# Rounded three-product matmuls replaced by plain 32-bit ones in a two-layer encoder step, with expert weights loaded earlier

## The chip, the cores and the metric

The kernel runs on one NeuronCore of a Trainium2 chip. TensorE multiplies matrices into PSUM (an instruction that loads the weights, LDWEIGHTS, and one that streams the moving operand, MATMUL). VectorE (DVE), ScalarE (ACT) and GpSimd (POOL) do the elementwise work, and SyncE (SP) issues most of the transfers. Each engine works through its own instructions in order, and waits on semaphores for the others. The metric is the device time of one execution in microseconds (us); lower is better.

## The reference

Two layers of a streaming encoder, on 512 prompt frames and 64 new frames of a running stream (576 rows in all, D_MODEL = 1024). All arrays are float32.

```python
# layer 0: forgetting attention (FoX) and stick-breaking (SB), 8 heads of 64 each
z = h @ w_in                                   # 1024 -> 3*512 + 8 + 3*512
qa, ka, va, f_logit, qb, kb, vb = split(z)
logf = log_sigmoid(f_logit + b_f);  cum = cumsum(logf)
p = softmax(where(visible, qa @ ka.T / 8 + cum_q - cum_k, -1e30));  oa = p @ va
zb = qb @ kb.T / 8                             # SB: weights from a reversed running sum
a = exp(log_sigmoid(zb) + later_sum(log_sigmoid(-zb)));  ob = a @ vb
y = concat(oa, ob) @ w_out                     # 1024 -> 1024
# layer 1: latent attention (MLA), 16 heads, its own w_out 1024 -> 1024
# in both layers:
x = layer_norm(alpha * x + y)
# mixture: top-1 of 4 groups, top-2 of its 8 experts, SwiGLU with hidden width 256
x = layer_norm(alpha * x + moe(x))
```

The outputs are the two streams' rows and the new cache rows (keys, values, log gates, latents).

## The kernel before, in words

**Stages.** For each layer: attention with its projections (`attend`), then one block that holds the output projection, the routing and the mixture (`MixOut` and `mixture`), then `combine`, which adds the experts' rows and normalises. In layer 1 `combine` of layer 0 also makes the latents. Engines meet at the end of each block.

**Layer 0's attention.** The 16 heads go as 8 pairs: pairs 0 to 3 are stick-breaking (SB), pairs 4 to 7 forgetting (FoX). A pair has 10 units (2 heads x 5 row tiles, the last of 64 rows). On TensorE a unit is scores (L632, L634), the turning of the probabilities (L644), and every second unit the products with the values (L657). Pair p + 1 is projected between the units of pair p: `AB_AFTER` says after which unit each half step goes (q0 ahead of the units, q1 after unit 0, k0 after 2, k1 after 3, kt after 4, v0 after 5, v1 after 7, vt after 8). A half step is 4 slices of 128 features, times two halves of 288 rows. Pair 0 is projected ahead of all units, after the products of the forget gate (`Gates.products`), and pair 7 projects nothing. kt and vt turn keys and values back for the stores.

**Rounded products.** Each of these products is `split_matmul`: both operands stand as a rounded half (`hi`) and the rest (`lo`), both read as F32R, and three matmuls make hi x hi, hi x lo and lo x hi. `split_hi` is a ScalarE copy that rounds, `split_lo` a VectorE subtraction:

```python
nc.tensor.matmul(dst, r32(ah), r32(bh), start=first, stop=False)
nc.tensor.matmul(dst, r32(ah), r32(bl), start=False, stop=False)
return nc.tensor.matmul(dst, r32(al), r32(bh), start=False, stop=last)
```

The input rows are split once at the start. The weights of each pair are split as `splits` says: after unit 1 the value weight of the next pair, after unit 4 the query weight and after unit 8 the key weight of the pair after it. In the last unit this stands ahead of the copy of the mixed values (`finish`, L936). In VectorE's list of pair 0's projection the splits stand among the copies (`first_copies`). SP's load of the next weight (`load_w`) waits for the split that reads the old one.

**The output projection.** `MixOut.tensor` runs 5 row tiles; a tile is 16 products (2 halves of 512 columns x 8 slices), in turn with the logits and the turning of earlier tiles. The weights lie in `w_gu[0]` and `w_gu[1]`, loaded during attention. ScalarE and VectorE split the mixed rows (`copy_mix`, per tile) and the weights (16 slices) into rooms of their own (`mix_rooms`), which lie where expert weights come later.

**The mixture.** 32 blocks of 64 rows, one expert each. Gate and up weights (2048 KB) and down weights (1024 KB) have six rooms each (DEEP = 6), filled by SP in order. The loads of the first six experts are issued in `MixOut.sync`: experts 0 and 1's gate and up weights once the weights are split, most of the rest when the output projection is done (`y_ready`), the last when the logits are. From expert 6 on SP waits for the block that frees the room. GpSimd gathers each block's rows (L1683) and scatters its results (L1694). TensorE's up products are L1745, its turning of the gathered rows L1735.

Other plain 32-bit matmuls of the kernel (scores, latents, experts) are not touched; L590 is one of them, in layer 1's projections.

## Time and profile before

| | |
|---|---|
| median of 3 runs | 1491.33 us (1490.42 to 1494.95) |
| the profiled execution | 1488.06 us, its span 1486.2 us |
| TensorE busy (matmuls; weight loads) | 1200.4 us (81%); 829.6 us (56%) |
| VectorE, ScalarE, GpSimd busy | 675.6 us (45%); 434.9 us (29%); 238.0 us (16%) |
| HBM read, written | 275.91 MB, 29.29 MB |

The span is what the trace shows from the first to the last event; the rest of the execution's time lies around it. The share of busy time is a mean over stages with different limits, so it says little about one change. In the timeline a row is a start, a duration, the engine, the source line, the operation and what it writes and reads, with the number of equal instructions in a row (x8) and, in brackets, how long the engine had been idle before it and what ended that. Matmuls are pipelined: their pace is the distance of two starts, not the duration. L199, L200 and L201 are the three matmuls of `split_matmul`, L189 and L193 the two splits. PEclk is the granted TensorE clock, with 1.00 for 2.4 GHz.

### The profile page before, as it was taken

The page shows a single profiled execution, that of the slowest core. Times are in us where ns is not written, and L with a number is a line of the kernel's source. Part 1 is how long each engine was busy: PE and PEld are TensorE (multiplying, and loading weights), DVE is VectorE, ACT ScalarE, POOL GpSimd, SP SyncE. Part 2 cuts the span into 40 slices and gives each one's busy share as a digit, 9 for nine tenths or more (in the row PEclk, how much of TensorE's full clock was granted, in tenths as well). Part 3 has the DMA queues.
Part 4 walks back from the last instruction along what each step waited for, and adds up shares of the span by engine and source line. Part 5 has one row for each costly group of instructions (what it writes and reads, how often), then busy time and mean ns, then how long its engine had stood idle before and what let it go on. Part 6 is the DMA issues. An engine that isn't in the chain of part 4 may idle for free. (4 is left out here: it accounts for less than half of the span.)

```text
span 1486.2 us, 24147 instructions
## 1 busy us (share of the span) xinstructions
PE 1200.4 (81%) x8148; PEld 829.6 (56%) x8148; DVE 675.6 (45%) x1855; ACT 434.9 (29%) x985; POOL 238.0 (16%) x370
## 2 busy tenths in 40 slices
PE   6887888996994998778479699999799499777750
PEld 4766677774873554434245567676587355444420
DVE  4455664444563442222164355556656345222217
ACT  3455664335200211101022144444621021101102
POOL 1111112222012222111100000000001223112116
PEclk9999999998995999999779899999999599999985
DMA  4222123422539999999560210000033999999945
GB/s 164 75 62 72 30 95 103 160 61 77 213 142 368 376 360 380 379 373 398 189 221 1 92 70 15 29 16 15 29 133 135 366 374 355 358 378 388 394 191 189
DMA packets 61382, 290.80 MB, mean 196 GB/s; under 512 B 12689, under 2 KB 23121, under 8 KB 44257
## 3 DMA queue, kind: packets, MB, share of 16 engines
q1 hardware_dynamic: 49408, 265.90, 48.5%
q0 software_dynamic: 10560, 18.90, 4.0%
q10 hardware_dynamic: 1312, 4.72, 0.8%
q8 instruction: 56, 0.92, 0.3%
q14 instruction: 46, 0.37, 0.1%
HBM read 275.91 MB, written 29.29 MB: 205 GB/s over the span
## 5 line engine op out<-in xcount | busy, mean ns | idle before, releaser
L1745 PE MATMUL psum<-w_gu,moe_xgT 128*64 128x256 f32 x1968 | 259.8, 408 | 71.9 <-DMA w_gu<-in_w_gate_up 54.4
L1745 PEld LDWEIGHTS psum<-w_gu,moe_xgT 128*64 128x64 f32 x1968 | 153.8, 145 | 162.3 <-issue 115.2
L199 PE MATMUL psum<-x_hi,ab_w_hi 128*128 128x288 f32 x384 | 125.5, 327 | 7.4 <-ACT ab_k_tok L723 4.7
L1792 ACT ACTIVATE moe_silu<-psum 64x256 f32<-64x256 f32 x64 | 24.2, 378 | 338.8 <-PE psum L1745 294.1
L1816 DVE COPY moe_xgT<-psum 128x512 f32<-128x512 f32 x64 | 44.3, 692 | 164.1 <-PE psum L1735 163.2
L201 PE MATMUL psum<-x_hi,ab_w_lo 128*128 128x288 f32 x384 | 115.4, 301 | 0.0
L200 PE MATMUL psum<-x_lo,ab_w_hi 128*128 128x288 f32 x384 | 115.4, 300 | 0.0
L1694 POOL DMA_INDIRECT y_d<-mix,moe_slots x60 | 55.5, 925 | 363.5 <-DVE mix L1829 357.5
L1762 PE MATMUL psum<-w_dn,moe_hidT 128*64 128x512 f32 x352 | 85.1, 604 | 2.2 <-issue 2.2
L1824 DVE COPY moe_hidT<-psum 128x128 f32<-128x128 f32 x64 | 18.7, 292 | 144.3 <-PE psum L1753 142.8
L199 PEld LDWEIGHTS psum<-x_hi,ab_w_hi 128*128 128x128 f32 x384 | 74.3, 193 | 13.5 <-issue 11.8
L1797 ACT ACTIVATE mix<-psum 64x512 f32<-64x512 f32 x64 | 37.7, 589 | 134.8 <-PE psum L1762 134.8
L200 PEld LDWEIGHTS psum<-x_lo,ab_w_hi 128*128 128x128 f32 x384 | 74.1, 193 | 3.8 <-issue 2.4
L201 PEld LDWEIGHTS psum<-x_hi,ab_w_lo 128*128 128x128 f32 x384 | 73.7, 192 | 0.0
L199 PE MATMUL psum<-mix_w_hi,mix_mix_hi 128*128 128x512 f32 (+1 forms) x160 | 65.0, 406 | 9.7 <-DVE mix_w_lo L193 9.7
L1829 DVE COPY mix<-psum 64x512 f32<-64x512 f32 x64 | 44.4, 694 | 52.4 <-PE psum L1762 52.4
L632 PE MATMUL psum<-ab_kT,ab_q 128*128 128x128 f32 (+4 forms) x160 | 64.5, 510 | 4.2 <-DVE cum_tok L361 2.5
L780 ACT ACTIVATE mla_probs<-mla_score,mla_small 128x128 f32<-128x128 f32 (+4 forms) x80 | 48.3, 603 | 58.0 <-DVE mla_small L901 57.0
L201 PE MATMUL psum<-mix_w_hi,mix_mix_lo 128*128 128x512 f32 (+1 forms) x160 | 63.5, 397 | 0.0
L200 PE MATMUL psum<-mix_w_lo,mix_mix_hi 128*128 128x512 f32 (+1 forms) x160 | 63.5, 397 | 0.0
L1683 POOL DMA_INDIRECT mix<-x_d,moe_tokens x54 | 51.0, 945 | 61.0 <-issue 58.7
L632 PE MATMUL psum<-mla_kh,mla_q 96*128 96x128 f32 (+4 forms) x160 | 59.7, 479 | 0.9 <-DVE mla_q L872 0.9
(307 smaller groups left out, 2182.3 us busy)
## 6 DMA issues: line engine op xcount, KB each, us to landing
w_gu<-in_w_gate_up SPq DMA_DIRECT2D x54, 2048.0 KB, 34.9
w_dn<-in_w_down SPq DMA_DIRECT2D x44, 1024.0 KB, 36.8
xT<-in_w_down SPq DMA_DIRECT2D x20, 1024.0 KB, 40.1
w_gu<-in_w_gate_up SPq DMA_DIRECT2D x10, 1536.0 KB, 40.6
w_gu<-in_w_out SPq DMA_DIRECT2D x4, 2048.0 KB, 8.5
combine_ys<-y_d SPq DMA_DIRECT2D x16, 512.0 KB, 8.2
xT<-in_w_gate_up SPq DMA_DIRECT2D x10, 512.0 KB, 42.8
xT<-cum_d SPq DMA_DIRECT2D x8, 544.0 KB, 6.8
```

Source lines behind the costliest of these rows:

```text
L199: nc.tensor.matmul(dst, r32(ah), r32(bh), start=first, stop=False)
L200: nc.tensor.matmul(dst, r32(ah), r32(bl), start=False, stop=False)
L201: return nc.tensor.matmul(dst, r32(al), r32(bh), start=False, stop=last)
L632: last = nc.tensor.matmul(slot(u)[0:rows, 0:min(width, BANK)], q, key[:, 0:min(width, BANK)], start=True, stop=True)
L780: nc.scalar.activation(at_unit(probs, u)[0:rows], at_unit(score, u)[0:rows], ACT.Exp, scale=-1.0, bias=small[0:rows, u % NT, 0:1], accum_o ...
L1683: pool.indirect_dma_start(out=xg[n], out_offset=None, in_=k.x_d[:, :], in_offset=bass.IndirectOffsetOnAxis(ap=idx, axis=0), bounds_check=T ...
L1694: pool.indirect_dma_start(out=k.y_d[:, :], out_offset=bass.IndirectOffsetOnAxis(ap=idx, axis=0), in_=yo[n], in_offset=None, bounds_check=2 ...
L1745: last = nc.tensor.matmul(gu(s)[h * CB:(h + 1) * CB, 0:EH], xgT[:, s, j, :], gate_up_tile(k.w_gu[n], j)[:, h * EH:(h + 1) * EH], start=(j ...
L1762: last = nc.tensor.matmul(y(s)[h * CB:(h + 1) * CB, :], hidT[:, s, j, :], w_dn[n][:, j, h * BANK:(h + 1) * BANK], start=(j == 0), stop=(j ...
L1797: nc.scalar.activation(yo[n][:, 0:BANK], y(s)[0:CB, :], ACT.Copy).then_inc(y_act, 1)
L1816: nc.vector.tensor_copy(xgT[:, s, :, :].rearrange("p j q -> p (j q)"), xtr(s)).then_inc(xgT_ready, 1)
L1829: nc.vector.tensor_copy(yo[n][:, BANK:D], y(s)[CB:P, :]).then_inc(y_dve, 1)
```

## The change

All products of `split_matmul` become one plain float32 matmul on the operands as they are. The splits, their rooms and their semaphores go. What waited for a split now waits for the load of the weight or for the product that reads it: in layer 0 a projection waits for its weight's load, and the load of the next weight waits for the product before. On SP's queue the value weight's load moves behind the key store. The rows of the input get a tile of their own (`x_in_t`). The logarithms of the forget gate move behind the first query copy.

In the output projection the products read the mixed rows and `w_gu[0]`, `w_gu[1]` directly. So these two rooms are free only when the projection is done, and the others at its start: the gate and up weights of experts 2 to 4 and the down weights of experts 0 to 3 are issued at once, those of experts 0 and 1 when the projection is done. The gains and the router's weights move into the sixth room.

```diff
-def split_hi(nc, hi, a):
-    return nc.scalar.activation(r32(hi), a, ACT.Copy)
-def split_lo(nc, lo, a, hi):
-    return nc.vector.tensor_tensor(r32(lo), a, hi, ALU.subtract)
-def split_matmul(nc, dst, a, b, first, last):
...
 # Gates
-            sp.dma_start(k.xT[:, 4 * b:4 * b + 4, 0:T], k.x_t[:, 4 * b:4 * b + 4, :]).then_inc(self.xt_in[b], 16)
+            sp.dma_start(k.x_in_t[:, 4 * b:4 * b + 4, :], k.x_t[:, 4 * b:4 * b + 4, :]).then_inc(self.xt_in[b], 16)
...
-        pe.wait_ge(self.x_lo_done, J)
...
 # attend, SP
-                    hold(sp, passed, (s[f"lo{n}"], p))
+                    hold(sp, passed, (s["projected"], STEPS * (p - 1) + (1, 2, 4)[n]))
                     sp.dma_start(wp[n][:].rearrange("p j n -> p (j n)"), row(k.w_ab, p * 3 + n)).then_inc(s[f"w{n}_in"], 16)
...
-                    for n in range(3):
+                    for n in range(2):
                         if not last_w:
                             load_w(p + 2, n)
                     store(p + 1, 1 - par, kind, 0)
+                    if not last_w:
+                        load_w(p + 2, 2)
                     store(p + 1, 1 - par, kind, 1)
...
-                    for n in range(3):
-                        load_w(1, n)
+                    load_w(1, 0)
+                    load_w(1, 1)
                     store(0, 0, "sb", 0)
+                    load_w(1, 2)
                     gates.store(sp)
...
 # attend, TensorE
-                        banks_free(p, (0, 1, 3)[n], (s[f"lo{n}"], p + 1))
+                        banks_free(p, (0, 1, 3)[n], (s[f"w{n}_in"], 16 * (p + 1)))
...
-                            last = split_matmul(nc, halves[:, b, :], (w_hi[(par + n) % 2][:, j, :], w_lo[(par + n) % 2][:, j, :]),
-                                                (k.x_hi[:, j, at], k.x_lo[:, j, at]),
-                                                j == 0, j == J - 1)
+                            last = nc.tensor.matmul(halves[:, b, :], wp[n][:, j, :], k.x_in_t[:, j, at], start=(j == 0), stop=(j == J - 1))
...
-            def first_copies(split, copy_out, gates_part):
-
-                if not mla:
-                    split(0, 0, 0)
-                    split(0, 0, 1)
-                    gates_part()
+            def first_copies(copy_out, gates_part):
+
                 for step in copied:
                     copy_out(0, 0, step)
-                    if not mla:
-                        {"q1": lambda: split(0, 0, 2), "k1": lambda: split(1, 1, 0), "v1": lambda: split(1, 1, 1)}.get(step, lambda: None)()
+                    if step == "q1":
+                        gates_part()
...
-                        splits(split, p, par, u)
...
 # MixOut
-        small = room["small"][:, :, :].rearrange("p j n -> p (j n)")
+        small = k.w_gu[5][0].rearrange("p j n -> p (j n)")
...
-        sp.wait_ge(self.w_lo_done, 2 * J)
+        for n in range(3):
+            prefetch_gate_up(k, sp, layer, [n + 2])
+            prefetch_down(k, sp, layer, [n])
+        prefetch_down(k, sp, layer, [3])
+
+        sp.wait_ge(self.y_ready, NT)
         prefetch_gate_up(k, sp, layer, [0, 1])
-
-        sp.wait_ge(self.y_ready, NT)
-        for n in range(3):
-            prefetch_down(k, sp, layer, [n])
-            prefetch_gate_up(k, sp, layer, [n + 2])
-        prefetch_down(k, sp, layer, [3])
...
-            if first == 0:
-                pe.wait_ge(self.mixT_act, t + 1)
-                pe.wait_ge(self.mixT_dve, t + 1)
-                if t >= 2:
-                    pe.wait_ge(self.y_read, t - 1)
+            if first == 0 and t >= 2:
+                pe.wait_ge(self.y_read, t - 1)
...
-                if t == 0:
-                    pe.wait_ge(self.w_lo_done, n + 1)
-                part = lambda a: a[:, t % 2, j, 0:ROWS[t]]
-                done = split_matmul(nc, self.y(t)[0:ROWS[t], h * BANK:(h + 1) * BANK], (part(self.mix_hi), part(self.mix_lo)),
-                                    (self.w_hi[h][:, j, :], self.w_lo[h][:, j, :]), j == 0, j == J - 1)
+                if t == 0 and j == 0:
+                    pe.wait_ge(k.w_out_in[self.layer][h], 16)
+                done = nc.tensor.matmul(self.y(t)[0:ROWS[t], h * BANK:(h + 1) * BANK], self.mixT[:, j, t * P:t * P + ROWS[t]],
+                                        self.w[h][:, j, :], start=(j == 0), stop=(j == J - 1))
...
 # mixer_out_and_mixture: the rooms w_hi, w_lo, mix_hi, mix_lo go
```

## Rows read from the trace of the kernel before

**Rows 1.** Windows: busy us of PE, PEld, DVE, ACT, POOL; PEclk; DMA share; GB/s.
```profile
82.00:118.00 36.00, 30.27 (x231) 26.06 (x230) 19.92 (x37) 21.66 (x50) 4.72 (x16) 0.95 0.22 68
190.00:345.00 155.00, 137.87 (x1045) 115.93 (x1046) 74.76 (x206) 71.36 (x169) 31.66 (x77) 0.99 0.29 96
371.00:400.00 29.00, 29.00 (x134) 24.27 (x135) 19.55 (x30) 9.08 (x15) 1.72 (x2) 0.94 0.74 280
470.00:700.00 230.00, 197.27 (x1472) 109.65 (x1473) 74.09 (x193) 32.75 (x62) 50.14 (x54) 0.96 1.01 372
```

**Rows 2.** Groups by line and form: busy us, mean ns, idle before and releasers.
```profile
L189 ACT ACTIVATE ab_w_hi<-w_k 128x1024 fp32r<-128x1024 f32 x8 | 8.4, 1047 | 0.0
```

**Rows 3.** Timeline of TensorE, rounded products of 288 and of 512 columns.
```profile
313.40 0.29 PE L200 MATMUL psum<-x_lo,ab_w_hi 128*128 128x288 f32 x1
...
316.33 0.30 PE L201 MATMUL psum<-x_hi,ab_w_lo 128*128 128x288 f32 x1
...
430.16 0.39 PE L201 MATMUL psum<-mix_w_hi,mix_mix_lo 128*64 128x512 f32 x1
...
434.98 0.39 PE L201 MATMUL psum<-mix_w_hi,mix_mix_lo 128*64 128x512 f32 x1
```

**Rows 4.** Timeline of TensorE, plain products of layer 1, and what follows each.
```profile
848.82 4.14 PE L590 MATMUL psum<-mla_wq,mla_cqT 128*128 128x192 f32 x24 [0.52 <-DMA mla_wq<-in_w_uq]
852.79 0.27 PE L644 MATMUL psum<-ident,mla_probs 128*128 128x128 f32 x1
...
857.33 3.60 PE L590 MATMUL psum<-mla_ckvT,mla_wkv 128*128 128x512 f32 x8
860.76 0.38 PE L644 MATMUL psum<-ident,mla_probs 128*128 128x128 f32 x2
```

**Rows 5.** Groups of TensorE in layer 0's attention that waited.
```profile
L199 PE MATMUL psum<-x_hi,ab_w_hi 128*128 128x288 f32 x384 | 125.5, 327 | 7.4 <-ACT ab_k_tok L723 4.7 <-DVE ab_k_tok L881 1.6 <-DVE ab_q L879 1.0
L644 PE MATMUL psum<-ident,w_gu 128*128 128x128 f32 x160 | 28.9, 279 | 15.9 <-issue 5.3 <-ACT w_gu L777 5.0 <-DVE w_gu L930 3.1
L632 PE MATMUL psum<-ab_kT,ab_q 128*64 128x512 f32 x32 | 16.6, 601 | 1.7 <-DVE ab_score L920 1.7
L657 PE MATMUL psum<-ab_probsT,ab_v_all 128*64 128x64 f32 x160 | 6.9, 237 | 10.7 <-DVE mix L936 9.6 <-issue 1.1
L632 PE MATMUL psum<-ab_kT,ab_q 128*128 128x128 f32 x32 | 6.4, 329 | 2.5 <-DVE cum_tok L361 2.5
L570 PE MATMUL psum<-ident,ab_vT 128*128 128x128 f32 x32 | 5.3, 290 | 9.3 <-ACT ab_vT L723 8.5 <-DVE ab_vT L882 0.8
```

**Rows 6.** Timeline of VectorE, ahead of pair 0 and at its end.
```profile
46.56 1.23 DVE L193 TENSOR_TENSOR ab_w_lo<-w_k,ab_w_hi 128x1024 fp32r<-128x1024 f32 x1 [1.02 <-ACT ab_w_hi L189]
...
91.50 1.23 DVE L193 TENSOR_TENSOR ab_w_lo<-w_k,ab_w_hi 128x1024 fp32r<-128x1024 f32 x1 [1.37 <-ACT ab_w_hi L189]
92.64 0.28 DVE L936 COPY mix<-psum 128x128 f32 x1
```

**Rows 7.** Timeline of TensorE, the first output-projection product of each layer.
```profile
370.90 0.77 PE L199 MATMUL psum<-mix_w_hi,mix_mix_hi 128*128 128x512 f32 x1 [4.87 <-DVE mix_w_lo L193]
...
1077.51 0.77 PE L199 MATMUL psum<-mix_w_hi,mix_mix_hi 128*128 128x512 f32 x1 [4.88 <-DVE mix_w_lo L193]
```

**Rows 8.** Window at the start of layer 1's output projection, columns as in rows 1.
```profile
1075.00:1080.00 5.00, 2.49 (x6) 2.04 (x7) 5.00 (x8) 5.00 (x11) 0.00 (x0) 0.50 0.63 213
```

**Rows 9.** Timeline of SP: first load after layer 0's projection, first reload.
```profile
435.40 0.33 SPq L1050 DMA_DIRECT2D w_dn<-in_w_down  x1
...
477.86 0.33 SPq L1038 DMA_DIRECT2D w_gu<-in_w_gate_up  x1
```

**Rows 10.** Timeline of all engines: the first gather and the first use.
```profile
461.77 1.20 POOL L1683 DMA_INDIRECT mix<-x_d,moe_tokens  x1 [21.75 <-issue]
...
469.79 1.08 PE L1735 MATMUL psum<-ident,mix 64*128 64x64 f32 x8 [9.96 <-DMA mix<-x_d,moe_tokens]
```

**Rows 11.** All gathers (L1683): time from issue to landing.
```profile
DMA to landing us min/median/max: 5.3/10.3/12.8
```

**Rows 12.** Transfers by source: number, KB each, median us to landing.
```profile
w_gu<-in_w_out SPq DMA_DIRECT2D x4, 2048.0 KB, 8.5
```

## Prediction before the change was run

> **What bounds the kernel now.** I read the windows by stage first. In the attention of layer 0, TensorE is busy for 30.27 of 36 us within a pair of stick-breaking heads and for 137.87 of the 155 us that hold most of the forgetting heads, while VectorE and ScalarE are busy for about half; the out-projection keeps TensorE busy without a gap (29.00 of 29 us). In the mixture the DMA share is 1.01 at 372 GB/s [rows 1]. So layer 0 up to the mixture is paced by TensorE with some waits, and the mixture by its weight stream. The second view is the groups by line, for the price of a split [rows 2] and for what TensorE waited for, summed by form [rows 5]. The third is TensorE's timeline, for the pace of a rounded pass and of a plain pass [rows 3, 4]. The last views, round the out-projection and the start of the mixture, tell whether earlier weights would be used earlier [rows 7 to 11]. The reader is to see that the sum turns on one ratio: what two plain passes take against three rounded ones.
>
> **The price of a product.** In a run without gaps the 23 records of rounded passes over 288 columns start 0.133 us apart (313.40 to 316.33 is 22 steps), so three passes, one product, take 0.400 us. Over 512 columns 21 steps take 4.82 us, 0.2295 each, 0.689 a product [rows 3]. A plain 32-bit product appears as two records: 24 records over 192 columns take 3.97 us, 0.165 each; 8 over 512 columns take 3.43 us, 0.429 each [rows 4]. So the plain product over 512 columns takes 0.858 us, read directly. Over 288 columns no row stands: scaled by columns from the row of 512 it is 0.483, from that of 192 it is 0.496; I take the line through both, 0.488. The change adds 0.088 us to each of 384 projection products (8 pairs, three tensors, 8 slices, two halves), 33.8 us (32 to 37 by the two scalings), and 0.169 us to each of 80 products of an out-projection, 13.5 us a layer.
>
> The Trainium skill ("FP8 and Floating Point Precision", section TensorE Precision Notes) says that true FP32 goes through the array in four passes, the products of high and low halves. By that a product would take four times the rounded pass, 0.533 and 0.918 us, and the additions would be 51 us and 18.4 us a layer. The trace gives 0.858 where the rule gives 0.918, so it bears out the direction and not the full size.
>
> **Layer 0, the pairs.** Pairs 0 to 6 each project the next pair among their own units: 48 products, +4.2 us each, +29.6 us for seven. TensorE works in order, so this adds to the end except where it already waited.
> - The split of the second key weight lies on VectorE ahead of the last copies of a pair: VectorE starts it at 91.50 for 1.23 us, after ScalarE's half of some 1.05 us, and the last product with the values waits for the copy behind it [rows 2, 6]. Six pairs have this wait, 9.6 us together; the two pairs without the split wait 0.55 each (1.1 together) [rows 5]. Without the splits the six should fall to 0.55: 9.6 - 3.3 = -6.3 us.
> - In the four stick-breaking pairs TensorE waits 5.0 us together for the first probabilities, just after the first half of the query product. That half is 0.70 us longer and the chain before the probabilities does not depend on it, so I take 2.8 us as hidden. The wait for the transposed values, 8.5 us in four, follows the last half of the value product and hides four times 0.70, 2.8. The wait of the last scores, 1.7 in four, hides 1.7 [rows 5].
> - The other splits (three on each engine per pair, 1.23 and 1.05 us) cost nothing now outside these places, by the half-idle engines; I count no gain for them.
>
> Before the first pair 48 products add 4.2 us. Its first scores wait 2.5 us for copies that lie behind a split of 1.23 us at 46.56 [rows 5, 6]; I take back 1.3 there, and 0.6 of the 1.6 us that the value product waits behind another split [rows 5]: +2.3. The gate logarithms move behind the first query copy; they lie under the key product, 7.8 us of TensorE. Sum for layer 0: 29.6 - 6.3 - 2.8 - 2.8 - 1.7 + 2.3 = **+18.3**. High end, with nothing hidden but the six waits: 29.6 + 4.2 - 6.3 = 27.5. Low end, if one more split of 1.23 us per stick-breaking pair was in the way (4.9) and a third of the 4.7 us hides that the value product waits for ScalarE's copy of the keys [rows 5]: 11.8.
>
> The loads of the projection weights now wait for the product that reads the old ones, no longer for a split. The query weight is issued after the second half of its product and needed after five more half products, of 8 x 0.488 = 3.9 us each; a load of four times its size lands in 8.5 us [rows 12], so it is covered. On SP's queue the key store stands ahead of the value weight's load, and the value store behind it waits for a later step anyway. The gate stores now stand behind a wait for the first value product; what reads them comes four pairs later. On GpSimd's queue nothing is moved.
>
> **The out-projections, each layer.** The products add 13.5. The first one now waits 4.87 us for splits, 4.88 in layer 1 [rows 7]; without them it can follow the other engines' start, which I put 0.8 us behind attention's last product (an estimate): -4.0. In that wait the granted clock falls to 0.50, the lower of its two levels, and stays there to 1080, so that 2.5 us of products ran at half pace [rows 7, 8]; with no such wait I take that loss back, -1.3 (bounds 0 and -1.3). TensorE ends the stage 8.2 us later. The second half of the output weights lands 8.5 us after its issue [rows 12], and eight products of 0.858 stand ahead of it: about even. The 10 MB that SP now issues at once go behind these loads and the stage's parameters in its queue; ScalarE's stores of x share the engines with them, and are read only by the gathers, tens of us later.
>
> **The mixture.** Before, SP starts the bulk of the expert weights at 435.40, when the stage ends. The six rooms hold 18 MB (of 1024 KB), of which 14 come then. At 372 GB/s that takes 39 us, so they are in at about 475. SP's next load waits for the first block to free its room, at 477.86 [rows 9]. Earlier loads therefore fill rooms that were full in time: the stream after the first freed room starts with the first block, not with the stage. What is gained is the gather of the first block: issued at 461.77 into full queues, its rows are used at 469.79, 8.0 us later, while the shortest landing of all gathers is 5.3 [rows 10, 11]. With the rooms full beforehand I take -2.7 (bounds 0, and -5.4 if it falls by as much again), and -1.0 for what is left in the queues at 477.86 (bounds 0 and -2.5). From there 78 MB per layer go at the same rate. Per layer 8.2 - 2.7 - 1.0 = +4.5, for two **+9.0**, with ends of 0.6 and 19.
>
> **Sum.** 18.3 + 9.0 = +27.3. The profiled execution took 1488.06 us (1.86 beside its span of 1486.2), which is 3.3 below the median of the runs shown; 1515.4 on its scale, **1519** on that of the median. The ends give +12 and +46.5: 1504 to 1538.
>
> **Rivals.**
> - *Nothing hides* (8 in 100): each wait keeps its length, because what ends it moves with TensorE. 33.8 + 2 x 9.5 = +52.8, 1544. For it: the pairs feed ScalarE and VectorE from TensorE's scores. Against it: the two pairs without a split show the shorter last wait [rows 5].
> - *The early loads lift the whole stream* (9 in 100): if the mixture ends when its bytes are through, 6 MB more ahead of the stage's end are 16.9 us at 372 GB/s, so each layer gives 8.2 - 16.9 = -8.7: 18.3 - 17.4 = +0.9, 1492, no change. For it: the DMA share of 1.01 [rows 1]. Against it: the wait for a freed room at 477.86 [rows 9].
> - *The splitting engines set the pace of the pairs* (6 in 100), the other sign: with three splits of 1.23 us in VectorE's order per pair gone, each of seven pairs is shorter by 3.7 and the longer products lie in TensorE's waits: -25.8 + 2.3 + 9.0 = -14.5, 1477. It decides for faster once a pair saves over 11.3 / 7 = 1.6 us. Against it: TensorE busy for 137.87 of 155 us [rows 1].
> - *A plain product takes four rounded passes* (3 in 100): 44.8 for the pairs, 4.5 ahead of them, less the 13.6 hidden, and 9.4 a layer: +54.5, 1546. The row of 512 columns speaks against it [rows 4]. This is the rule of the page named above.
>
> **How the numbers follow.** The forecast has 74 in 100. The range goes from 1501 to 1546, so that it takes in the case of nothing hidden and leaves out 18 in 100; the likeliest case's own range is 1504 to 1538. A difference under 0.3% (4.5 us, about the spread of the three runs) is no change: faster 0.06, same 0.08, slower 0.86.
>
> **What would show it.** Projection records by twos, 0.24 apart, and out-projection records 0.43 apart; the copy that the last values wait for without a split ahead, and that wait near 0.55; the first out-projection product within 1 us of its stage, at full clock; SP's wait for the first freed room still there, with the DMA idle ahead of it; the gather in about 5 us. I am wrong if the 288-column pass is far from 0.24, if the pairs grow by much less than 2 us each, or if the mixture after its first block is shorter than before.

## The result, and the profile after

| | before | after |
|---|---|---|
| median, first comparison | 1490.42 us (7 runs, 1488.30 to 1494.95) | 1502.43 us (7 runs, 1499.60 to 1513.81) |
| ratio, 95% interval | | 1.0092 (1.0067 to 1.0117) |
| the profiled execution, its span | 1488.06, 1486.2 us | 1509.21, 1507.4 us |
| TensorE busy; VectorE; ScalarE | 1200.4; 675.6; 434.9 us | 1257.4; 614.1; 382.9 us |

The change makes the kernel slower, by 12.0 us between the medians and 13.7 by the ratio. The forecast had the sign; it had +27.3 us, twice the size. The two profiled executions differ by 21.2 us, more than the medians do: the profile of after lies 6.8 above its own median, the one of before 2.4 below. So stages are compared over several profiles, which the experiments below gave.

Windows of the kernel after, columns as in [rows 1]: stick-breaking pair 1, forgetting pair 4, pair 7 (which projects nothing), layer 0's output projection, and the 11 us ahead of the first reload.

```profile
95.20:141.40 46.20, 42.35 (x222) 30.76 (x220) 22.94 (x41) 25.24 (x57) 5.87 (x20) 0.93 0.20 59
...
233.60:274.50 40.90, 38.98 (x221) 28.27 (x222) 14.03 (x53) 13.25 (x37) 8.81 (x20) 1.00 0.29 93
...
356.20:379.50 23.30, 17.59 (x115) 11.24 (x114) 12.16 (x47) 11.31 (x32) 8.47 (x20) 0.83 0.13 40
...
380.20:460.10 79.90, 79.85 (x233) 37.49 (x234) 27.61 (x82) 3.07 (x3) 7.29 (x7) 0.97 0.55 214
...
486.00:496.90 10.90, 6.19 (x42) 4.22 (x43) 0.69 (x1) 0.00 (x0) 7.82 (x8) 0.60 0.35 115
```

Stages of the kernel before, as windows of its own lengths: stick-breaking pairs 1 and 3, forgetting pair 6, and layer 0's output projection.

```profile
93.90:139.30 45.40, 38.01 (x269) 31.92 (x269) 26.11 (x44) 27.56 (x60) 5.83 (x20) 0.92 0.20 61
...
184.70:229.70 45.00, 35.34 (x271) 29.59 (x270) 26.11 (x44) 27.56 (x60) 5.83 (x20) 1.00 0.26 85
...
307.80:344.70 36.90, 34.97 (x270) 29.58 (x269) 15.13 (x54) 14.32 (x38) 8.89 (x20) 1.00 0.20 61
...
370.90:435.40 64.50, 64.50 (x314) 51.78 (x315) 39.10 (x100) 11.87 (x18) 6.10 (x4) 0.97 0.40 151
```

The reader is to see that a forgetting pair at full clock grew from 36.90 to 40.90, TensorE's busy time with it (34.97 to 38.98). Stick-breaking pair 1 grew by 0.8 us at nearly the same clock although TensorE is busy 4.3 us longer in it: most of the added work went into its waits. Over all profiles these pairs do not grow at all (below).

Groups of TensorE in layer 0's attention after, as in [rows 5] (w_q and w_k stand in groups of their own):

```profile
L545 PE MATMUL psum<-x_in_t,w_v 128*128 128x288 f32 x256 | 65.9, 412 | 4.8 <-DVE ab_k_tok L817 3.9 <-ACT ab_k_tok L669 0.9
...
L608 PE MATMUL psum<-ident,w_gu 128*128 128x128 f32 x160 | 29.1, 280 | 12.3 <-issue 5.3 <-DVE w_gu L862 3.5 <-ACT w_gu L716 3.3
...
L621 PE MATMUL psum<-ab_probsT,ab_v_all 128*64 128x64 f32 x160 | 8.0, 260 | 4.9 <-issue 3.5 <-DVE mix L868 1.4
...
L536 PE MATMUL psum<-ident,ab_vT 128*128 128x128 f32 x32 | 5.9, 317 | 8.2 <-ACT ab_vT L669 7.4 <-DVE ab_vT L818 0.8
```

The wait at the end of the pairs (L621) fell from 10.7 to 4.9 us, near the 8 x 0.55 = 4.4 of the forecast; the wait of the last scores (1.7 before) is gone.

Timeline of TensorE after: plain projection products, and the output projection of layer 1 at its start and end.

```profile
327.50 4.04 PE L545 MATMUL psum<-x_in_t,w_k 128*128 128x288 f32 x16
331.38 0.38 PE L608 MATMUL psum<-ident,w_gu 128*128 128x128 f32 x2
...
380.25 4.61 PE L1100 MATMUL psum<-w_gu,mix 128*128 128x512 f32 x5 [0.70 <-PEq L435]
...
1091.21 4.10 PE L1100 MATMUL psum<-w_gu,mix 128*128 128x512 f32 x9 [0.70 <-PEq L435]
...
1159.76 8.75 PE L1100 MATMUL psum<-w_gu,mix 128*64 128x512 f32 x20
```

Sixteen records, eight products, take 3.88 us to the next instruction: 0.2425 a record, 0.485 a product (forecast 0.488). Twenty records over 512 columns give 0.43 each. The first product follows 0.70 us of idle time ([rows 7]: 4.87). In this profile layer 0's first five records take 4.61 us, twice that pace: the granted clock was 0.50 from 375.2 to 385.4, that is from the end of pair 7 on.

The start of layer 0's mixture after answers [rows 9 to 11]. First the timeline of SP, then that of GpSimd and TensorE, then the landing times of all gathers, and last the window behind the first gather's issue, before and then after:

```profile
460.13 15.12 SPq L969 DMA_DIRECT2D w_gu<-in_w_gate_up  x3
475.30 0.43 SPq L969 DMA_DIRECT2D xT<-in_w_gate_up  x1
...
496.88 0.33 SPq L969 DMA_DIRECT2D w_gu<-in_w_gate_up  x1
```

```profile
486.53 1.20 POOL L1580 DMA_INDIRECT mix<-x_d,moe_tokens  x1 [21.77 <-issue]
...
489.78 1.09 PE L1632 MATMUL psum<-ident,mix 64*128 64x64 f32 x8 [5.19 <-DMA mix<-x_d,moe_tokens]
```

```profile
DMA to landing us min/median/max: 2.8/10.0/12.5
```

```profile
461.70:469.80 8.10, 0.01 (x1) 0.04 (x1) 0.00 (x0) 0.00 (x0) 5.96 (x7) 0.50 1.01 361
...
486.50:490.00 3.50, 0.22 (x2) 0.25 (x3) 0.00 (x0) 0.00 (x0) 2.86 (x3) 0.50 0.36 125
```

SP still waits for the first freed room, at 496.88, with the DMA engines at a share of 0.35 ahead of it, so the stream was not lifted. The first gather takes 3.25 us to its use, with the DMA engines at a share of 0.36; before it took 8.0 [rows 10], at a share of 1.01.

### The profile page after: what moved, and what is told of

The parts are those of the page before. It is cut to its first block and busy times, and to the rows that moved or that the text cites. A ratio compares the mean times of both kernels' runs of the same rounds, so it can differ in the third digit from the quotient of the medians.

```text
span 1507.4 us, 22837 instructions
## 1 busy us (share of the span) xinstructions
PE 1257.4 (83%) x7604; PEld 788.1 (52%) x7604; DVE 614.1 (41%) x1781; ACT 382.9 (25%) x911; POOL 237.5 (16%) x370
## 5 line engine op out<-in xcount | busy, mean ns | idle before, releaser
L1100 PE MATMUL psum<-w_gu,mix 128*128 128x512 f32 (+1 forms) x320 | 142.9, 603 | 1.4 <-PEq L435 1.4
L1713 DVE COPY moe_xgT<-psum 128x512 f32<-128x512 f32 x64 | 44.3, 692 | 152.5 <-PE psum L1632 151.7
L1100 PEld LDWEIGHTS psum<-w_gu,mix 128*128 128x128 f32 (+1 forms) x320 | 57.2, 182 | 76.5 <-issue 76.4
L1694 ACT ACTIVATE mix<-psum 64x512 f32<-64x512 f32 x64 | 37.7, 589 | 135.1 <-PE psum L1659 135.1
L545 PE MATMUL psum<-x_in_t,w_v 128*128 128x288 f32 x256 | 65.9, 412 | 4.8 <-DVE ab_k_tok L817 3.9
L545 PE MATMUL psum<-x_in_t,w_q 128*128 128x288 f32 x256 | 66.3, 414 | 0.0
L545 PE MATMUL psum<-x_in_t,w_k 128*128 128x288 f32 x256 | 64.6, 406 | 1.0 <-DVE ab_q L815 1.0
L545 PEld LDWEIGHTS psum<-x_in_t,w_k 128*128 128x128 f32 x256 | 48.6, 190 | 19.1 <-issue 6.2
L545 PEld LDWEIGHTS psum<-x_in_t,w_q 128*128 128x128 f32 x256 | 49.9, 195 | 14.1
L545 PEld LDWEIGHTS psum<-x_in_t,w_v 128*128 128x128 f32 x256 | 47.4, 190 | 18.7 <-issue 6.6
L943 POOL TENSOR_SCALAR_AFFINE_SELECT ab_score<-ab_score 128x128 f32<-128x128 f32 (+1 forms) x80 | 23.5, 293 | 197.4 <-DVE ab_score L841 118.4
```

The costliest lines, as they stand in the source:

```text
L545: last = nc.tensor.matmul(halves[:, b, :], wp[n][:, j, :], k.x_in_t[:, j, at], start=(j == 0), stop=(j == J - 1))
L1100: done = nc.tensor.matmul(self.y(t)[0:ROWS[t], h * BANK:(h + 1) * BANK], self.mixT[:, j, t * P:t * P + ROWS[t]], self.w[h][:, j, :], start ...
L1694: nc.scalar.activation(yo[n][:, 0:BANK], y(s)[0:CB, :], ACT.Copy).then_inc(y_act, 1)
L1713: nc.vector.tensor_copy(xgT[:, s, :, :].rearrange("p j q -> p (j q)"), xtr(s)).then_inc(xgT_ready, 1)
```

## The experiments

**The same kernels again.** No edit.

> The changed kernel once more, unaltered, to see how far two of its executions differ stage by stage. If the 21.2 us by which the first profile stands above the one of before are a property of the kernel, the stages repeat within 1 us each: first output-projection product at 380.3, stage's end at 460.1, first gathered rows used at 489.8, layer 1's projection from 1091.2 to 1168.5. If the granted clock differs from execution to execution, the median comes out near 1502 again and a profile near that time shows the first output projection 2 to 3 us shorter (77 instead of 79.9 us, as in layer 1), and pair 7 about 1.5 us shorter.

Measured: 1505.52 us (ratio 1.0074, 1.0048 to 1.0100). Pair 7 took 21.68 us (clock 0.92, in the first profile 0.83) and layer 0's output projection 77.3, so the 4.2 us that these two stages had more in the first profile are clock, not kernel. Here layer 1's output projection took the 79.9, at a clock of 0.97.

> The kernel before once more, unaltered, for a second profile of it. Its first profile, 1488.06 us, lies below the median of its runs by 2 to 4 us. If that is the granted clock, a profile near 1492 shows one or two stretches (pair 7, the first output projection, the dynamic blocks or the last stage) with a lower clock and all other stages within 1 us; the stick-breaking pairs 45.0 to 45.5 us and the forgetting pairs 38.4, 39.7 and 36.9 again, so that the clock loss at the head of pair 5 is a property of the kernel.

Measured: the profile fell at 1500.27 us, further off than the 1492 that was named; the attention ended at 371.6 where the first profile has 366.0. Two windows of it, pairs 0 and 3:

```profile
50.00:96.30 46.30, 40.17 (x269) 33.81 (x269) 25.97 (x43) 27.66 (x60) 6.03 (x20) 0.87 0.22 66
...
188.20:234.00 45.80, 38.53 (x269) 32.45 (x269) 26.09 (x44) 27.55 (x60) 5.83 (x20) 0.91 0.27 84
```

At a clock of 0.91 instead of 1.00 TensorE is busy 3.2 us longer in pair 3, and the pair is 0.8 longer. Pair 5 again takes 39.7. One profile is thus no measure for a few us. Below, the length of a pair is the time from the end of the last value product of one pair to that of the next (pair 0: from its first scores). Lengths of before are means over three profiles with the old attention (the two of the kernel before and that of the output projections alone), lengths of after over four with the new one.

**One half of the change at a time.** Layer 0's attention as after and the rest as before; then the reverse.

> Layer 0's attention as changed (plain projections, no weight splits), both output projections and the loads of the experts as before. By the prediction's terms +18.3 us. If the changed kernel's trace is right that the attention grows by less (+12 at the last value product), +12 us, and the mixture behind it passes that on whole, since it starts with the end of the output projection. If the mixture's stream absorbed it (it is limited by its bytes), under +5 us.

> Layer 0's attention as before, both output projections plain with the early loads. By the prediction's terms +9.0 us (4.5 a layer). By the stages of the changed kernel's trace: -4.2 for the first product, +12.9 for the products, -5.5 for gather and backlog, so +3.2 a layer, +6.4 us. If the early loads lift the whole stream: -17 us and the products +17, near 0.

Measured: projections alone 1498.31 against 1492.01, ratio 1.0043 (1.0024 to 1.0061), +6.3 us; output projections alone 1499.39, 1.0069 (1.0039 to 1.0098), +7.4. The forecast had 18.3 and 9.0. So the error lies in layer 0's attention, and the mixture passes on what comes to it: in the profile of the first, +10.4 us at the end of layer 0's output projection and +9.9 at the end of the span.

**The longer products alone.** One plain product of the rounded halves takes the place of the three. The products with the low halves are left out; the splits stay.

```diff
-    nc.tensor.matmul(dst, r32(ah), r32(bh), start=first, stop=False)
-    nc.tensor.matmul(dst, r32(ah), r32(bl), start=False, stop=False)
-    return nc.tensor.matmul(dst, r32(al), r32(bh), start=False, stop=last)
+    return nc.tensor.matmul(dst, ah, bh, start=first, stop=last)
```

> The kernel before with one edit: each group of three rounded products is one plain 32-bit product of the rounded halves hi x hi. The products with the low halves are left out; every split, wait and load stays. This prices the longer products alone. By the prediction's terms 33.8 in the projections, less the 7.3 us of waits that hide, and 13.5 per output projection: +53.5 us. If the waits of the stick-breaking pairs hide more (3 us a pair more), +42 us. If the removal of the splits, not the hiding, is what was put too low, +53 us here while the attention alone gives +12 without the splits.

Measured: 1536.62, ratio 1.0283 (1.0257 to 1.0309), +44.6. Of the theories named ahead of the run this fits the one in which the stick-breaking pairs hide more (+42), not the prediction's terms (+53.5). The first scores come 4.1 us later than before, a forgetting pair takes 42.9 (before 38.5), but a stick-breaking pair 46.1 (before 45.5): of 4.1 us more products 0.5 shows. Groups of TensorE over pairs 1 to 3, before:

```profile
L199 PE MATMUL psum<-x_hi,ab_w_hi 128*128 128x288 f32 x144 | 47.5, 330 | 3.5 <-ACT ab_k_tok L723 3.5
...
L644 PE MATMUL psum<-ident,w_gu 128*128 128x128 f32 x60 | 10.7, 277 | 6.9 <-ACT w_gu L777 4.1 <-ACT ab_probsT L723 2.1 <-issue 0.8
...
L570 PE MATMUL psum<-ident,ab_vT 128*128 128x128 f32 x12 | 2.1, 308 | 6.4 <-ACT ab_vT L723 6.4
L570 PE MATMUL psum<-ident,ab_kT 128*128 128x128 f32 x12 | 1.9, 279 | 2.3 <-DVE ab_kT L877 2.3
```

and with the plain pass alone:

```profile
L199 PE MATMUL psum<-x_hi,ab_w_hi 128*128 128x288 f32 x288 | 74.4, 412 | 2.9 <-DVE ab_k_tok L879 2.9
L642 PE MATMUL psum<-ident,w_gu 128*128 128x128 f32 x60 | 10.7, 277 | 4.5 <-ACT w_gu L775 2.3 <-ACT ab_probsT L721 1.1 <-issue 1.1
...
L568 PE MATMUL psum<-ident,ab_vT 128*128 128x128 f32 x12 | 1.9, 279 | 4.4 <-ACT ab_vT L721 4.4
L568 PE MATMUL psum<-ident,ab_kT 128*128 128x128 f32 x12 | 1.8, 272 | 0.0
```

The waits that the forecast named shrink as it said (first probabilities 4.1 to 2.3, transposed values 6.4 to 4.4, in three pairs). Others that it left out shrink by as much: transposed keys 2.3 to 0, key tokens 3.5 to 2.9, copied probabilities 2.1 to 1.1. Together that is 7.7 us, 2.6 a pair. The rest goes with the clock: over the four stick-breaking pairs it was 0.97 in the mean here, and 0.93 in the three old profiles.

**Fewer products.** In layer 0's projections the two products with low halves are left out; every split stays.

```diff
-                            last = split_matmul(nc, halves[:, b, :], (w_hi[...], w_lo[...]), (k.x_hi[...], k.x_lo[...]), j == 0, j == J - 1)
+                            last = nc.tensor.matmul(halves[:, b, :], r32(w_hi[...]), r32(k.x_hi[...]), start=(j == 0), stop=(j == J - 1))
```

> The kernel before with one rounded pass, hi x hi, in layer 0's projections in place of three; the products with the low halves are left out, every split, wait and load stays. TensorE has 48 x 0.266 = 12.8 us less per pair. If TensorE paces all pairs but for the named waits, as the prediction's sum had it, a stick-breaking pair falls from 45.5 by 11 to 13 us and a forgetting pair from 38.4 by as much: -85 us and more in all. If the other engines' chain stands close under TensorE in the stick-breaking pairs, they fall by 5 us at most (to 40 or more) while the forgetting pairs fall by 8 or more; then longer products must be hidden there in part, as the plain pass alone showed (+0.6 us a stick-breaking pair for 4.0 us of products).

Measured: 1458.18, ratio 0.9789 (0.9767 to 0.9810), -32 us, not -85. Windows of pairs 3 and 6:

```profile
179.80:225.90 46.10, 30.43 (x175) 22.65 (x173) 26.10 (x44) 27.49 (x60) 5.83 (x20) 0.80 0.25 83
...
286.60:314.90 28.30, 24.17 (x174) 18.09 (x173) 14.93 (x54) 13.99 (x38) 8.90 (x20) 0.94 0.24 79
```

A stick-breaking pair does not shrink at all (45.8 in the mean) when 12.8 us of products go; a forgetting pair falls by 8.9. TensorE's waits in pair 3 grow from 9.7 to 15.7 us, and its clock falls to 0.80, which returns some of the time; how much of the floor is the other engines' chain and how much the clock, this run does not separate.

**Which chain closes a pair.** The traces show it. From the last value product of a pair one goes back, at each step to what released the instruction or, where nothing did, to the instruction before it on its engine. In the first profile of before the chain of stick-breaking pair 3 (44.9 us) lies on ScalarE for 12.7 us, on VectorE for 10.2 and on TensorE for only 7.6, though TensorE is busy for 35.3; most of the rest are the short times between instructions. All three weight splits of the pair stand in it, each as ScalarE's rounding copy and then VectorE's subtraction. VectorE's timeline there (L918 is the running sum of a unit, L936 the copy of the mixed values):

```profile
199.54 1.23 DVE L193 TENSOR_TENSOR ab_w_lo<-w_v,ab_w_hi 128x1024 fp32r<-128x1024 f32 x1 [0.91 <-ACT ab_w_hi L189]
200.69 0.95 DVE L918 TENSOR_TENSOR_SCAN ab_bias<-ab_ones,ab_score 128x384 f32<-128x384 f32 x1
...
212.06 1.23 DVE L193 TENSOR_TENSOR ab_w_lo<-w_q,ab_w_hi 128x1024 fp32r<-128x1024 f32 x1 [2.02 <-ACT ab_w_hi L189]
213.21 1.22 DVE L918 TENSOR_TENSOR_SCAN ab_bias<-ab_ones,ab_score 128x512 f32<-128x512 f32 x1
...
227.33 1.23 DVE L193 TENSOR_TENSOR ab_w_lo<-w_k,ab_w_hi 128x1024 fp32r<-128x1024 f32 x1 [1.37 <-ACT ab_w_hi L189]
228.47 0.28 DVE L936 COPY mix<-psum 128x128 f32 x1
```

VectorE stands idle until ScalarE's copy is done (0.91, 2.02 and 1.37 us) and then subtracts for 1.23, with the unit's own work waiting behind. In the twelve stick-breaking pairs of the three old profiles two or three of the three splits stand in the chain, and TensorE holds 6 to 10 us of it (16 in one pair, at a clock of 0.87). In the sixteen of the four new profiles it holds 26 to 34 us: there TensorE closes the pair. In the forgetting pairs it did so already before (34.6 of 36.9 us in pair 6).

**The splits alone.** VectorE's splits of the projection weights are taken out; ScalarE's stay. First the high half is read in place of the low one (values about double, which changes how many blocks layer 1's mixture runs, so only the attention is read), then a constant zero as the low half.

```diff
                 def split(p, par, n):
-                    hold(dve, passed, (s[f"hi{n}"], p + 1))
-                    split_lo(nc, w_lo[(par + n) % 2][:], wp[n][:], w_hi[(par + n) % 2][:]).then_inc(s[f"lo{n}"], 1)
+                    pass
...
+                        pool.memset(w_lo[a][:], 0.0).then_inc(s["zeroed"], 1)
```

> The kernel before without VectorE's splits of the projection weights in layer 0. The three rounded products stay three (the low half of the weight is left out, the high half is read in its place), and ScalarE's splits stay. This prices the removal of the splits alone. By the prediction's terms -6.3 for the six end-of-pair waits and -1.9 ahead of the first pair, -8.2 us. From the two runs that differ by all the splits (the plain pass with splits and the plain projections without them: 21.45 against 9.85 us of attention), about -11.6 with ScalarE's part: between -9 and -12 us, with a forgetting pair near 36.9 and no low clock at the head of pair 5. If the splits were already hidden, within 2 us of before.

> The kernel before without VectorE's splits of the projection weights; the low half of the weight is a constant zero, so that the three products stay three and hi x hi and hi x lo of the input are kept. ScalarE's splits stay. By the prediction's terms -6.3 and -1.9, -8.2 us. If the end waits also bring clock losses behind them, -9 to -12. If the splits are hidden by idle engines, within 2 us.

Measured: the first ends its attention at 359.5, 8.7 before the mean of three profiles of before (368.2). The second takes 1480.76, ratio 0.9931 (0.9908 to 0.9953), -9.5 us. Its windows of pairs 3 and 6:

```profile
176.40:218.40 42.00, 36.25 (x269) 30.72 (x269) 23.00 (x41) 28.09 (x60) 5.84 (x20) 0.97 0.27 91
...
292.80:329.80 37.00, 35.07 (x269) 29.62 (x269) 14.11 (x53) 14.21 (x38) 8.78 (x20) 1.00 0.18 61
```

With 3.7 us of VectorE's work less, a stick-breaking pair takes 42.9 (44.2 in the first run) where it took 45.5, a forgetting pair 37.2 (37.7) where it took 38.5, and the first scores come 2.5 us (2.0) earlier. Two limits: the profile of the second run, 1472.56, is the fastest of its six executions and lies 8.2 below their median; and the two runs differ in the values that are multiplied and in clock (0.89 in all four pairs of the first, 0.91 to 0.97 in the second). By the timed runs the whole effect is 9.5 us, beside 8.2 by the prediction's terms.

**One split moved.** The second key weight's split behind the last copy of a pair.

```diff
-                if u == 8 and not last(2):
+                if u == UNITS and not last(2):
                     split(p + 2, par, 1)
```

> The kernel before with one step moved: the split of the second key weight stands behind the last copy of a pair, not ahead of it. By the prediction's term the six waits of 9.6 us fall to 3.3, -6.3 us. If such a wait also costs the clock behind it (the head of pair 5 ran at 0.50 for some 3 us), -7.5 to -9. If the split merely delays the next pair's first step on VectorE, under 2 us.

Measured: 1487.63 against 1491.93, ratio 0.9980 (0.9965 to 0.9995), -4.3 us where the prediction's term gives -6.3. Three of the stick-breaking pairs take 43.7 to 43.8 (45.5 before; 44.9 in the one old pair at a clock of 1.00), the fourth 45.3 at a clock of 0.96. Forgetting pairs take 38.1 to 38.2, all three: the end wait is 0.55 and pair 5's clock loss is gone, but the split now delays the next pair's first probabilities by 1.0 us. So the theory that the split merely moves its delay holds in part.

**The early loads withheld.**

```diff
-        for n in range(3):
-            prefetch_gate_up(k, sp, layer, [n + 2])
-            prefetch_down(k, sp, layer, [n])
-        prefetch_down(k, sp, layer, [3])
+        prefetch_gate_up(k, sp, layer, [2, 3])
         sp.wait_ge(self.y_ready, NT)
-        prefetch_gate_up(k, sp, layer, [0, 1])
+        for n in range(3):
+            prefetch_down(k, sp, layer, [n])
+            prefetch_gate_up(k, sp, layer, [(0, 1, 4)[n]])
+        prefetch_down(k, sp, layer, [3])
```

> The changed kernel with the expert loads ordered as before: 4 MB ahead of the output projection's end, the other 14 MB behind it. By the prediction's term (gather -2.7, queues -1.0) 3.7 a layer, +7.4 us over the changed kernel. By the stages of the traces (gather 4.9, first freed room 0.9) 5.8 a layer, +11.6 over it. If the early loads lift the whole stream, 14 MB at 372 GB/s, 37 us a layer.

Measured: 1514.03, ratio 1.0170 (1.0142 to 1.0197) to before; 8.5 and 11.6 us above the two medians of after. The first gather takes 8.25 us again:

```profile
479.15 1.20 POOL L1580 DMA_INDIRECT mix<-x_d,moe_tokens  x1 [21.75 <-issue]
...
487.40 1.09 PE L1632 MATMUL psum<-ident,mix 64*128 64x64 f32 x8 [10.19 <-DMA mix<-x_d,moe_tokens]
```

So the early loads give 5.0 us a layer through the gather, and do not lift the stream. The run moves 6 MB back behind the output projection (4 MB are issued early, not 10), so a lifted stream would have shown as 16.9 us a layer, as in the prediction's rival; the 37 named ahead of the run count 14 MB, which is too many.

**Towards a faster kernel.** The rounded products kept, their splits in a better order; then the forgetting pairs' key split on GpSimd.

```diff
+                if u == UNITS and kind == "sb":
+                    split(p + 2, par, 1)
+                if u == 0 and kind == "fox" and p > SB_PAIRS and not last(1):
+                    split(p + 1, 1 - par, 1)
...
-        copy_mix(1)
         for h in range(2):
...
+        copy_mix(1)
```

> The kernel before with its rounded products and all splits, in another order: the split of the second key weight behind the last copy of a stick-breaking pair, and behind the first unit of the next forgetting pair (there the copy that waits a whole split at the pair's head costs 1.0 us); in the output projection the split of the second row tile stands behind the 16 weight splits. From the run with the key split moved alone -4.3; two forgetting heads -2.0; the first output-projection product 1.2 us earlier in each layer, -2.4: -8.7 us, 1483. If the second row tile's split then comes late (it is ready some 13 us after the first product, its tile is due after 11), the last term is lost: -6. If the gain of the moved key split was noise, within 2 us of before plus nothing.

Measured: 1487.91, ratio 0.9981 (0.9966 to 0.9997), no better than the moved split alone: a miss. The first output-projection product came 1.1 us earlier, but the forgetting pairs stayed at 38.2 to 38.8.

```diff
+                            if p + 2 < PAIRS:
+                                hold(pool, passed, (s["hi1"], p + 3))
+                                nc.gpsimd.tensor_tensor(r32(w_lo[(par + 1) % 2][:]), wp[1][:], w_hi[(par + 1) % 2][:],
+                                                        ALU.subtract).then_inc(s["lo1"], 1)
```

> The kernel before with its rounded products: the key split behind the last copy of a stick-breaking pair, in forgetting pairs 4 and 5 on GpSimd behind its last bias (an add of the same size takes 2.98 us there, and GpSimd has nothing else until the next pair), and the second row tile's split behind the weight splits of the output projection. From the run that moved the splits alone: stick-breaking pairs near 43.7 at full clock; the forgetting pairs 5 and 6, 38.2 each there, fall to 37.1 as without VectorE's splits, -2.2; so -4.5 to -7 against before, 1484 to 1486. If GpSimd's split comes too late for the next pair's bias, the forgetting pairs stay at 38 and more, and the gain at 2 to 4 us.

Measured: 1485.42 against 1492.50, ratio 0.9957 (0.9940 to 0.9973), -7.1 us: faster than both kernels. The forgetting pairs 5 and 6 fell to 37.9 and 37.7 only. GpSimd's split runs from 266.45 to 268.81. The next pair's bias starts at 269.10, released by VectorE's copy of `ab_cumq`, which takes 1.02 us beside GpSimd's subtraction, here and again at 305.78, and 0.24 in the other pairs and in the run before:

```profile
266.45 2.36 POOL L1026 TENSOR_TENSOR ab_w_lo<-w_k,ab_w_hi 128x1024 fp32r<-128x1024 f32 x1 [20.48 <-ACT ab_w_hi L189]
267.88 1.02 DVE L958 COPY ab_cumq<-cum_tok 128x5 f32<-128x5 f32 x2
269.10 0.37 POOL L1006 TENSOR_SCALAR ab_bias<-xT,ab_cumq 128x128 f32<-128x128 f32 x1 [0.29 <-DVE ab_cumq L958]
```

## Why the prediction had the sign and not the size

The terms of the sum (layer 0's by pairs: 4.2 of products each, less the waits that were named), against the means of three profiles with the old attention and four with the new one (us):

| term | forecast | measured |
|---|---|---|
| ahead of pair 0 | +2.3 | +0.7 (49.3 to 50.0) |
| four stick-breaking pairs | +6.0 | -0.9 (45.5 to 45.3 each) |
| three forgetting pairs | +10.0 | +7.1 (38.5 to 40.9 each) |
| pair 7 | 0 | +1.2, clock |
| first output-projection product, a layer | -4.0 | -4.2 |
| the stage's products, a layer | +12.2 | +12.8 at full clock |
| gather and queues, a layer | -3.7 | -5.0 and 0 to -1.0 |

The measured column sums to 8.1 + 2 x 3.1, some 14 us, beside 12.0 to 13.7 by the timed runs. The forecast sums to 27.3, and the stick-breaking pairs carry 6.9 of the difference. The prediction's own sign of being wrong, pairs that "grow by much less than 2 us each", came true for these four.

- *The price of a product was right.* 0.485 and 0.86 us, measured. By the Trainium skill ("FP8 and Floating Point Precision", section TensorE Precision Notes) FP32 takes four passes; the trace has 2 x 0.2425 / 0.133 = 3.65 rounded passes at 288 columns, so the rule gives the direction and a tenth too much.
- *The step that failed is the path:* "So layer 0 up to the mixture is paced by TensorE with some waits", and from it "this adds to the end except where it already waited". It holds for the forgetting pairs, which fill most of the window of 155 us that it was read from. In the stick-breaking pairs the chain ran through ScalarE and VectorE, with TensorE on it for 6 to 10 of 45 us, and with one pass in place of three, 12.8 us of products less, the pair stayed at 45.8 (at a clock of 0.80). TensorE's busy share (30.27 of 36 us) did not show this. Two terms of the sum rest on the step.
- *First term, the hiding:* 2.8 + 2.8 + 1.7 us for the four pairs, so that 2.4 of 4.2 us were to show in each. Measured with the splits still there, 0.5 of 4.1 showed: some 14 us hidden and not 7.3. By the timed runs this is the larger miss of the two: +44.6 instead of +53.5, of which the output projections have 1.7, against -9.5 instead of -8.2 for VectorE's splits.
- *Second term:* "The other splits ... cost nothing now outside these places, by the half-idle engines; I count no gain for them." VectorE is busy 26 of 45 us in a stick-breaking pair, yet the splits stood in the chain that closes it, ScalarE's copy and VectorE's wait and subtraction one after the other. Taking VectorE's three out shortened the pair by 2.6 us in one profile and 1.3 in the other, at unequal clocks, where the forecast had 0.9 for the end wait alone. Ahead of pair 0 it is the same: the products cost 4.1 us as forecast, and taking all splits out gave back 3.4, not 1.9.
- *The two terms do not add.* Taken one by one, the products cost a stick-breaking pair 0.5 us and the removal of VectorE's splits gives back 1.3 to 2.6; the change as a whole shortened it by 0.2. Without the splits the chain over ScalarE and VectorE is shorter, and then more of the products shows (from 42.9 or 44.2 to 45.3 us). At a clock of 1.00 the one old pair took 44.9 us, and seven of the eight new ones 44.3 to 44.4. How much of the miss in these pairs belongs to either term stays open: by the profiles it depends on which is taken first.
- *The third rival* (the splitting engines set the pace) was right in kind for these four pairs and wrong in size, since the plain products put TensorE on the path instead. The row set against it, TensorE busy for 137.87 of 155 us, is mostly of forgetting pairs.
- *The range held by luck.* The measured 1502.4 lies just above its lower edge of 1501, and below 1504, the low end of the likeliest case. Layer 0's attention grew by 8.1 us, less than its own low end of 11.8; the two output projections with the start of their mixtures, +6 where their low end was 0.6, made up for it.
- *The forgetting pairs went nearly as forecast:* +4.3 for the products (forecast 4.2). Taking the splits out as well gave 2.0 a pair (42.9 to 40.9), where the forecast had 0.9; most of the rest is the clock (0.97 and 0.96 in pairs 5 and 6 with the plain pass alone, 1.00 after).
- *The output projections went as forecast,* start, products and gather. The gather is faster by 5 us, near the end of the range that was given (5.4): once most of the early loads are in, it lands in 3 us and not in the 5.3 that was the shortest before.
- *The rival of the lifted stream* fell: the wait for the first freed room stayed, and 6 MB issued later cost 5 us a layer, not 16.9.

## What to carry to other kernels

A busy share does not show whether an engine stands in the chain that closes a stage. Follow that chain back from the stage's last instruction before pricing a change, separately for each kind of stage: here TensorE was busy for 35 of 45 us with only 8 of them on the chain, while half-idle engines held most of it. Where two chains are about even, a longer product and a removed helper must not be summed; measure each alone and both together. Compare stages over several profiles when the effect is below one per cent.

## What the runs showed of the hardware

- In all three profiles of the old attention a gap of 1.89 us on TensorE at the end of pair 4 was followed by 3.4 us at a clock of 0.50 (in the first until 271.8), and pair 5 took 39.7 us; with a gap of 0.55 and no such fall it took 38.1 (key split moved). The same gap of 1.89 at the end of pair 5 was followed by a clock of 1.00 each time.
- Two profiles of the same kernel differ by 12.2 us (1488.06 and 1500.27), with the clock of a stick-breaking pair between 0.87 and 1.00.
- GpSimd takes 2.36 us for the subtraction that VectorE does in 1.23, and VectorE's two small copies that fell into its end took 1.02 us together instead of 0.24.
- The first gather of 64 rows in a layer is used 3.0 to 3.3 us after its issue with the early loads, and 7.8 to 8.5 with the late ones.
